# x by k-tile, the first projection accumulated over k in six PSUM banks, q projected transposed, and the f chain one head ahead

## What was changed

- x is loaded by k-tile: eight transfers of 512 KB (128 features, all 1,024 tokens), in turn with the weight units; the first weight unit comes in two halves. `pre` is loaded from ScalarE's queue.
- f0 goes ahead of q. Heads 0, 1 and 2 are accumulated together: for each k-tile 18 matmuls into six banks (four of Z, two of S), where TensorE waits for k-tile k of x and of the weights. Head 3 follows on its own in two banks.
- ScalarE squares all of x in four instructions of 128x2048, VectorE adds them in three of 128x2048 and one of 128x1024; GpSimd does nothing ahead of the levels. The sums over features are two matmuls of 512 columns ahead of k-tile 6.
- q is projected with the weights as the stationary operand and the window's 256 tokens as the moving operand: 192 matmuls of 256 columns in place of 96 of 512. The result is already transposed: 16 transposes and four copies fall away. `q_scale` multiplies by R, ScalarE and VectorE make the gate in QF.
- FT has two buffers. In f0 the first steps of head h + 1 (`f_scale`, `f_exp`, `clamp`, `f_sigmoid`) stand between the steps of head h. In f1 `f_scale`, `f_exp` and `f_sigmoid` of head h + 1 follow `f_sums` of head h, and the copies of the first half's result come ahead of head 4.
- The small constants are loaded ahead of unit 6.

```diff
@@ -50,12 +50,12 @@
...
-SEGMENTS = ((1, 2 * P, 2 * P), (1, 0, 2 * P), (0, 0, HALF))
+SEGMENTS = ((slice(0, 2), 0, HALF),)
...
-STAGES = (("q", 2, 2, 4), ("f0", 1, 8, 4), ("v0", 1, 8, 4), ("f1", 1, 8, 4), ("v1", 1, 8, 4), ("mq", 1, 2, 4),
+STAGES = (("f0", 1, 6, 4), ("q", 2, 2, 4), ("v0", 1, 8, 4), ("f1", 1, 8, 4), ("v1", 1, 8, 4), ("mq", 1, 2, 4),
...
@@ -172,33 +172,31 @@
...
-        xhi = [at("xhi_a", XA, [P, KB, HALF], F32R), at("xhi_b", XA + 32, [P, KB, HALF], F32R)]
-        xlo = [at("xlo_a", XA + 16, [P, KB, HALF], F32R), at("xlo_b", XA + 48, [P, KB, HALF], F32R)]
+        XS = at("XS", XA, [P, 2, 2, KB, HALF], F32R)
+        xhi = [XS[:, half, 0] for half in range(2)]
+        xlo = [XS[:, half, 1] for half in range(2)]
...
+        SQ = at("SQ", A3, [P, 4, 2, SEQ])
+        FT = [at("FT0", A1 + 12, [P, SEQ]), at("FT1", A3 + 16, [P, SEQ])]
+        QE = at("QE", A3 + 24, [P, 4, HALF])
...
@@ -336,6 +333,32 @@
...
+        def f_job(h, half):
+            return JOB[f"f{h // 4}"] + (2 * (h % 4) if h != 3 else 4) + half
...
@@ -442,39 +460,66 @@
...
+            for k in range(KB):
+                u = UNIT["f0"] + k // 2
+                if k == 0:
+                    pe.wait_ge(s_w_lo_half, 1)
+                else:
+                    split(pe, u)
+                pe.wait_ge(s_xlo, k + 1)
+                if k == KB - 2:
+                    sums()
+                for h in range(3):
+                    wh, wl = w_hi[slot(u)][:, k % 2, h * P:(h + 1) * P], w_lo[slot(u)][:, k % 2, h * P:(h + 1) * P]
+                    for half in range(2):
+                        mm(f_bank(h, half), wh, xhi[half][:, k, :], start=(k == 0), stop=False)
+                        mm(f_bank(h, half), wh, xlo[half][:, k, :], start=False, stop=False)
+                        ins = mm(f_bank(h, half), wl, xhi[half][:, k, :], start=False, stop=(k == KB - 1))
+                        if k == KB - 1:
+                            ins.then_inc(s_side if h == 2 else s_job, 1)
+            head_job(f_job(3, 0), UNIT["f0"], 3 * P, last=True, between={2: [rt_turn(0)], 4: [rt_turn(1)]})
+            def q_job(ch, between):
+                for i in range(2):
+                    job_taken(pe, JOB["q"] + 2 * ch + i - BANKS)
+                for part in range(2):
+                    for k in range(KB):
+                        u = UNIT["q"] + 4 * ch + k // 2
+                        split(pe, u)
+                        xh, xl = xhi[1][:, k, 2 * P:], xlo[1][:, k, 2 * P:]
+                        for i in range(2):
+                            j = JOB["q"] + 2 * ch + i
+                            out = bank(j)[:, part * 2 * P:(part + 1) * 2 * P]
+                            c = (2 * i + part) * P
+                            wh, wl = w_hi[slot(u)][:, k % 2, c:c + P], w_lo[slot(u)][:, k % 2, c:c + P]
+                            mm(out, wh, xh, start=(k == 0), stop=False)
+                            mm(out, wh, xl, start=False, stop=False)
+                            ins = mm(out, wl, xh, start=False, stop=(k == KB - 1))
+                            if part and k == KB - 1:
+                                ins.then_inc(s_job, 1)
+                        if part and k == KB - 1:
...
@@ -542,19 +587,15 @@
...
                 return work
+            q_job(0, {4: [kd_turn(0)]})
+            q_job(1, {0: [kd_turn(1)], 13: [kd_turn(2)]})
             for b in range(2):
                 f, v = f"f{b}", f"v{b}"
-                for i in range(4):
-                    between = {2: {2: [kd_turn(4 * b)]}, 3: {2: [kd_turn(4 * b + 1)]}}.get(i, {})
-                    if b == 0 and i < 2:
-                        between = ({1: [sums(1)], 7: [sums(2), rt_turn(1)]},
-                                   {0: [q_turn(0, 0)], 1: [q_turn(0, 1)], 3: [rt_turn(2)], 5: [q_turn(1, 0)], 7: [q_turn(1, 1)]})[i]
-                    if b == 1 and i == 0:
-                        between = {2: [mix(0, 0)], 4: [mix(0, 1)]}
...
@@ -725,32 +766,27 @@
...
+            def load_x(k):
+                sp.dma_start(x_raw[:, k, :].rearrange("p (a n) -> p a n", a=2),
+                             t["x0"][:, k // 2, :, k % 2, :].rearrange("a p n -> p a n")).then_inc(s_x_in[k], 16)
+            load_x(0)
+            src, i = UNITS[0]
+            sp.dma_start(w_raw[0][:, 0, :], t[src][i][:, 0, :]).then_inc(s_w_first, 16)
+            load_x(1)
+            sp.dma_start(w_raw[0][:, 1, :], t[src][i][:, 1, :]).then_inc(s_w_in[0], 16)
             for p in range(1, 4):
-                load_x(0, p)
...
-            for u in range(UNIT["f0"], len(UNITS)):
-                if u == UNIT["f0"] + 2:
...
@@ -782,53 +818,52 @@
...
+            def x_high(k):
+                act.wait_ge(s_x_in[k], 16)
+                A(XS[:, :, 0, k, :], x_raw[:, k, :].rearrange("p (a n) -> p a n", a=2), ACT.Copy, scale=pre_col[:, 0, k:k + 1])\
+                    .then_inc(s_xhi, 1)
...
             for dst, src in ((lb2[:, :, :], "lb"), (ident[:, :], "ident")):
                 act.dma_start(dst, t[src]).then_inc(s_first, 16)
             nc.scalar.preload_act_table_set("natural_log_exp_and_others")
             act.wait_ge(s_pre, 16)
-            for p in range(4):
-                x_high(0, p)
+            x_high(0)
+            act.wait_ge(s_w_first, 16)
+            A(w_hi[0][:, 0], w_raw[0][:, 0], ACT.Copy).then_inc(s_w_hi_half, 1)
+            x_high(1)
+            act.wait_ge(s_w_in[0], 16)
+            A(w_hi[0][:, 1], w_raw[0][:, 1], ACT.Copy).then_inc(s_w_hi, 1)
+            for p in range(1, 4):
+                x_high(2 * p)
+                x_high(2 * p + 1)
                 w_high(p, p + 1)
-                x_square(p)
-            w_high(4, 5)
-            for p in range(4):
-                x_high(1, p)
...
+                x_square(p - 1)
+            x_square(3)
             act.wait_ge(s_lb_diff, 1)
             A(lbt[:, :, :], lb2[:, :, :], ACT.Exp).then_inc(s_lb_exp, 1)
...
@@ -842,51 +877,28 @@
...
             def q_exp(j):
-                sigmoid_exp(j, QE[:, j, :], nrt[:, 6 + j % 2:7 + j % 2], s_qe)
+                job_taken(act, JOB["q"] + j)
+                A(QE[:, j, :].rearrange("p (h t) -> p h t", h=2), QF[:, 2 * j:2 * j + 2, :], ACT.Exp, scale=-1.0).then_inc(s_qe, 1)
...
@@ -929,35 +941,57 @@
...
+                if b:
+                    act.wait_ge(s_q, 4)
+                    o_copy(0, 0)
+                    o_copy(0, 1)
+                f_exp(4 * b)
+                f_sigmoid(4 * b)
                 for i in range(4):
...
+                    if b:
+                        f_log(h)
+                        f_decay(h)
+                        if i == 2:
+                            w_high(22, 24)
+                        if i < 3:
+                            f_exp(h + 1)
+                            f_sigmoid(h + 1)
+                        if i:
+                            kd_copy(h - 1)
+                        continue
+                    if i:
+                        w_high(6 + 2 * i, 7 + 2 * i)
+                    if i < 3:
+                        f_exp(h + 1)
                     f_log(h)
-                    if i == 3:
-                        kd_copy(h - 1)
-                    if b == i == 0:
-                        w_high(12, 14)
+                    if i < 3:
+                        f_sigmoid(h + 1)
+                    w_high(6 + 2 * i + (i > 0), 8 + 2 * i)
                     f_decay(h)
+                    if i == 1:
+                        kd_copy(0)
+                    if i == 2:
+                        kd_copy(1)
+                        q_exp(0)
+                        q_exp(1)
+                if b == 0:
+                    q_sigmoid(0)
+                    q_sigmoid(1)
+                    w_high(14, 16)
...
@@ -1251,86 +1280,78 @@
...
+            def square_sum(into, of, n):
+                dve.wait_ge(s_xsq, max(into, of) + 1)
+                if n:
+                    dve.wait_ge(s_xacc, n)
+                TT(SQ[:, into], SQ[:, into], SQ[:, of], ALU.add).then_inc(s_xacc, 1)
...
+            x_low(4)
+            x_low(5)
+            w_low(2, 3)
+            square_sum(1, 0, 0)
+            x_low(6)
+            x_low(7)
+            w_low(3, 4)
+            square_sum(1, 2, 1)
+            square_sum(1, 3, 2)
+            dve.wait_ge(s_xacc, 3)
+            TT(SQ[:, 1, 0, :], SQ[:, 1, 0, :], SQ[:, 1, 1, :], ALU.add).then_inc(s_xacc, 1)
...
             def q_gate(j):
...
+                TT(QF[:, 2 * j:2 * j + 2, :], QF[:, 2 * j:2 * j + 2, :], QE[:, j, :].rearrange("p (h t) -> p h t", h=2), ALU.mult)\
+                    .then_inc(s_q, 1)
...
@@ -1787,34 +1840,8 @@
...
+                pool.wait_ge(s_q, 2 * b + 2)
...
```

More of the change, by code:

```diff
@@ L200, in build @@
         ST = at("ST", A3 + 22, [P, 4, P])
-        QT0 = at("QT0", A3 + 24, [P, 2, D])
         O = at("O", A3 + 24, [P, 2, D])
@@ L412, in jobs, with head_job @@
                         work()
-            def head_job(j, unit, col, last, ready=None, between={}):
```

(67 more changed lines are left out.)

329 lines of the change are left out of this document (126 added, 203 removed).

## The computation

```
xn = rms_norm(h, pre_norm_g[0])
z  = xn @ a_w_in[0]                      # columns: q, f, i (v), g_main, mq, g_mem
f  = lb + (1 - lb) * sigmoid(f_pre)      # forget gate, 8 heads of 128
k  = (1 - lb) * sigmoid(-f_pre)
q  = silu(q_pre)
S_t = diag(f_t) S_{t-1} + k_t v_t^T ;  o_t = S_t^T q_t
```

## Where the time went without the edit

| What | Value |
|---|---|
| runs | 537.46, 539.42, 542.66 us; median 539.42 |
| profiled execution, slowest core (core 5), span | 543.6 us |
| spans of the eight cores | 530.9 to 543.6 us |
| busy: TensorE, VectorE, ScalarE, GpSimd | 92%, 62%, 55%, 35% of the span |
| first 10 us, TensorE busy | 1.05 us |
| 30 to 40 us, TensorE busy | 0.23 us |
| 50 to 90 us, TensorE busy | all of it |
| HBM read over the span | 65.50 MB |

### One profiled run, no edit

One profiled execution on the slowest core, in us unless ns is written; L12 is line 12 of the kernel. 1 busy time (PEld: TensorE's weight loads), 2 busy tenths in 40 slices (PEclk: granted clock), 3 DMA queues, 4 the chain that ended last, 5 costly groups with the idle time before them and its releaser, 6 DMA issues.

```text
span 543.6 us, 6623 instructions; the slowest of 8 cores (530.9 to 543.6 us)
## 1 busy us (share of the span) xinstructions
PE 502.7 (92%) x2484; PEld 415.7 (76%) x2484; DVE 335.1 (62%) x433; ACT 298.8 (55%) x487; POOL 188.3 (35%) x95
## 2 busy tenths in 40 slices
PE   3819999999999999999999999999999899889995
PEld 2607788778889888778898888888877788557973
DVE  3998765667422245577325664556553976699785
ACT  5717564565322254573316487874545964586871
POOL 0870000019830000049800373521403544551474
PEclk9968999999999999999999898988999898999999
DMA  8963001300031002100036654634528556966461
GB/s 229 329 211 117 1 1 39 117 0 1 1 116 40 1 0 90 66 1 0 4 114 213 213 164 147 224 126 132 182 101 275 200 154 213 298 193 191 152 194 39
DMA packets 19903, 66.45 MB, mean 122 GB/s; under 512 B 3232, under 2 KB 3616, under 8 KB 19488
## 3 DMA queue, kind: packets, MB, share of 16 engines
q1 hardware_dynamic: 19584, 65.96, 37.8%
q10 hardware_dynamic: 288, 0.07, 0.1%
HBM read 65.50 MB, written 0.52 MB: 121 GB/s over the span
## 4 chain that ended last, share of the span: by engine, by line
PE 59%; DVE 20%; ACT 9%; DMA 5%; issue 3%; POOL 2%; POOLq 1%; SPq 0%; DVEq 0%; ACTq 0%
PE Z L402 14%; PE Z L404 13%; PE Z L403 13%; DVE w_lo L1247 5%; PE S L510 5%; PE S L377 3%; DVE xlo_b L1258 3%; DVE CP L1354 3%; PE S L523 2%; POOL w_lo L1787 2%; ACT FT L889 2%; DVE FE L1333 2%; DMA w_raw<-in_b_in 2%; ACT FT L883 2%; ACT FT L882 2%
## 5 line engine op out<-in xcount | busy, mean ns | idle before, releaser
L1787 POOL TENSOR_TENSOR w_lo<-w_raw,w_hi 128x1024 fp32r<-128x1024 f32 x36 | 96.8, 2696 | 161.0 <-ACT w_hi L789 161.0
L1247 DVE TENSOR_TENSOR w_lo<-w_raw,w_hi 128x1024 fp32r<-128x1024 f32 x71 | 115.9, 1654 | 51.2 <-ACT w_hi L789 51.1
L789 ACT ACTIVATE w_hi<-w_raw 128x1024 fp32r<-128x1024 f32 x107 | 109.6, 1057 | 51.7 <-DMA w_raw<-in_a_in 23.1
L402 PE MATMUL Z<-w_hi,xhi_b 128*128 128x512 f32 x160 | 70.0, 437 | 22.7 <-DVE w_lo L1247 13.8
L1824 POOL TENSOR_TENSOR E<-E,KW 128x512 f32<-128x512 f32 x16 | 28.1, 1755 | 171.8 <-ACT E L918 171.4
L404 PE MATMUL Z<-w_hi,xlo_b 128*128 128x512 f32 x160 | 65.9, 412 | 0.0
L403 PE MATMUL Z<-w_lo,xhi_b 128*128 128x512 f32 x160 | 65.7, 411 | 0.0
L402 PEld LDWEIGHTS Z<-w_hi,xhi_b 128*128 128x128 f32 x160 | 32.5, 203 | 29.9 <-DVE w_lo L1247 15.5
L404 PEld LDWEIGHTS Z<-w_hi,xlo_b 128*128 128x128 f32 x160 | 32.2, 201 | 7.2
L403 PEld LDWEIGHTS Z<-w_lo,xhi_b 128*128 128x128 f32 x160 | 32.6, 204 | 5.6
L1389 DVE COPY_PREDICATED PT<-level_mask,S 128x512 f32<-128x512 uint8 x14 | 12.5, 896 | 28.2 <-issue 28.2
(11 more groups left out here) (276 smaller groups left out, 1166.6 us busy)
## 6 DMA issues: line engine op xcount, KB each, us to landing
w_raw<-in_a_in SPq DMA_DIRECT2D x40, 512.0 KB, 3.6
w_raw<-in_b_in SPq DMA_DIRECT2D x24, 512.0 KB, 5.0
w_raw<-in_mem_kv SPq DMA_DIRECT2D x16, 512.0 KB, 4.1
w_raw<-in_a_out SPq DMA_DIRECT2D x12, 512.0 KB, 3.3
w_raw<-in_b_out SPq DMA_DIRECT2D x12, 512.0 KB, 4.3
x_raw<-in_x SPq DMA_DIRECT2D x8, 256.0 KB, 11.0
x_raw<-in_x SPq DMA_DIRECT2D x4, 512.0 KB, 13.1
w_raw<-in_kv SPq DMA_DIRECT2D x4, 512.0 KB, 6.3
```

Of the source, the lines that this page charges most:

```text
L402: mm(bank(j), hi(k), wh, start=(n == 0), stop=False)
L789: A(w_hi[slot(u)][:, :, :], w_raw[slot(u)][:, :, :], ACT.Copy).then_inc(s_w_hi, 1)
L1247: TT(w_lo[slot(u)][:, :, :], w_raw[slot(u)][:, :, :], w_hi[slot(u)][:, :, :].bitcast(F32), ALU.subtract)\
L1787: GT(w_lo[slot(u)][:, :, :], w_raw[slot(u)][:, :, :], w_hi[slot(u)][:, :, :].bitcast(F32), ALU.subtract)\
```

## A guess before measuring

TensorE, busy 92% of the span, was taken as the bound, with its waits and low clock. Counted from zero, v0's second pair came at 97.8 us instead of 112.75; 539.42 - 15 = 524.5 us, range 519 to 533.

## On the chip

The kernel now needs 3.1% less time.

The changed kernel takes **524.3 us** (median of four runs, the fastest 523.1), the kernel before 541.0 beside it: a ratio of 0.969, 95% interval 0.964 to 0.974. The forecast was 524.5, with a range of 519 to 533. The total was met; as the trace shows, several of its terms were not, and they cancelled.

A forecast was written before the change was run, and what follows sets the result against it.

The forecast's parts named there:

- The stall in q: TensorE's five waits for later w_lo, 14.1 us before, longest 11.7; waits of 3.6 us were expected to remain.
- Start of TensorE, kept at 9.0: First matmul at 9.0 us, as before, provided x_0 lands at 5.5 us.
- the same bytes: Ahead of the first weights on the queue: 512 KB of x and 256 of weights, instead of 256 and 512.
- rival C: x lands late: rows of 2 KB keep transfers to 250 GB/s, sums 4 us late, 528.5 us; chance 14%.
- Low clock at the start: First six matmul steps took 2.73 us for 1.36; 1.4 us kept for the low clock.
- Three heads over k: Heads 0 to 2 in f0: 144 matmuls at 0.227, 32.7 us; sums tie with TensorE, block ends at 44.8.
- Head 3: After the three heads: 48 matmuls 10.9 us, two turns of R with switches 2.1; ends at 57.8.
- q: 192 matmuls of 256 columns at 0.121, 23.2 us; waits of 2.3 for unit 11, 1.3 for unit 14.
- rival A: q's short matmuls do not shorten: +0.1 to +1.8 us, at most 541.3, chance 6%; far end 580, 3%.
- Mark: Second pair of v0 starts at 97.8 us, where it was 112.75; gain 15.0.
- the same products stand: Behind v0's second pair the stretch to the end stays as long as before, 431 us.
- Rival B: Chain's order starves q and v0: one more missed hand-over in f0, gain 8, 531.5 us; chance 17%.

The follow-up runs named there:

- the loop order: Heads 0 to 2 one after the other over all k, instead of together per k-tile, against the changed kernel: 537.4 us, ratio 0.993.
- the chain: f chains of heads 0 to 3 one after the other, without the next head's first steps ahead, against the changed kernel: 542.6 us, ratio 1.000.

## Review

### Why the prediction was right, and where it was not

- **The stall in q** (14.1 us of waits before; the forecast left 3.6, and 1.6 stayed on core 3): right in place and cause. Both experiments with the squares show that GpSimd held VectorE up (7.8 us of the mark when moved off GpSimd in the kernel before, 9.7 when put back in the changed one). The prices overlap: 9.7 for this, 10.4 for the loop order and 16.7 for the chain add up to far more than the 13.2 that all won at the mark: the parts need one another.
- **Start of TensorE, kept at 9.0: wrong.** 13.1 on core 3, 11.3 on the mean, 2.3 later than before. The step that failed was "the same bytes": with x in two blocks of 2 KB pieces the first ten us moved 102 GB/s on core 3, not 186 as on core 5 of before (147 to 155 against 200 on the mean of the cores). I had put that into rival C, but only for the sums, not for the start. Rows of 4 KB brought back 0.6 us of it on the first chip and 1.3 on the third.
- **Low clock at the start**, 1.4: mis-sized. On core 3 twelve matmuls took the 5.29 us from 13.07 to 18.36 where the full clock needs 2.7, so 2.6.
- **Three heads over k**: 0.227 a step and 4.08 per k-tile, right. The tie at the sums was one: 0 to 1.9 us of wait, 0.9 on the mean, and none with rows. The sums cost 1.3, not 1.7. The block ended at 50.2, not 44.8: of these 5.4 us the late start is 4.1 and the low clock 1.2.
- **Head 3**: 11.8, not 13.0. The term of the turns was mis-sized: I had charged R's two turns 2.1 us from records of two per fp32 matmul; a transpose leaves one, and a turn costs 0.36.
- **q**: 0.12 a step (forecast 0.121), so rival A is refuted. By the "Back-to-back issue gap" of the Trainium skill's TensorE: Matmul & The Clock Gate it would be 0.109; here the measurement decides. The wait for unit 11 was 1.4 to 1.8, forecast 2.3. The wait for unit 14, forecast 1.3, shows on no core.
- **Mark**: on core 3 the diagonals start at 101.6. The forecast's mark of 97.8 plus the 1.6 is 99.4, so 2.2 late; on the mean of the cores 1.3 late. The gain at the mark was 13.2, not 15.0.
- **Behind the mark, "the same products stand": wrong.** The products do, the waits do not: the stretch is 3.8 us shorter, 2.3 of it by waits that went. I had taken the last mark as all that matters and never listed before's waits in v0 and v1, where two of 1.0 us for KP stood, though the change moves the turn that waited.
- So 524.5 was met by 1.8 less than forecast at the mark and 3.8 more behind it. The 15.0 was also taken from a median of 539.42, which is 541.0 with the fourth run, so that the gain between the medians is 16.7. That all this ended 0.2 from the forecast is luck: the slowest core alone scatters by more. Rival B had the right mechanism in the wrong strength: without the chain one head ahead its price is 17 us, with it 1.6. C came true in part: x was late, by 2.3 us at the start and 0.9 at the sums.

### What to carry to other kernels

When an engine's instruction takes several times its usual length, look at what GpSimd runs at that moment; moving that to an engine that sat idle gave, here, half of this change's gain with no reordering. When inputs arrive slowly, run the first products over the arriving index in as many banks as there are, and lay each arriving piece out as one block of long rows; check the GB/s of the first stretches, not the bytes. A forecast by a mark must also list the waits behind the mark on every line that the change moves.
